# A transformer block on one core: the gated delta rule's preparation split anew over the engines, and projections started on four output tiles at once instead of two

### Which function is being tuned?

```python
# gated delta rule, per head and direction, chunks of the sequence
decay = exp(where(incl, g[i] - g[j], -inf))
tmat  = eye + where(strict, (k*beta) @ k.T * decay, 0)
u, w  = triangular_solve(tmat, [v*beta, k*beta*exp(g)])
qk    = (q @ k.T) * decay
for each chunk:
    v_new = u - w @ state
    o     = (q*exp(g)) @ state + qk @ v_new
    state = state * exp(g_last) + (k*exp(g_last - g)).T @ v_new

# closing norms and the projections behind them
x = x + rms_norm(y @ w_out, g_mix_post)
q = rms_norm(x, g_cross_pre) @ w_cq            # "cq": 8 output tiles of 128
x = x + rms_norm(cross(q, mem) @ w_co, g_cross_post)
h = rms_norm(x, g_ffn_pre) @ w_gate_up         # "gu": 44 output tiles of 128
x = x + rms_norm(swiglu(h) @ w_down, g_ffn_post)
```

### What does the change do?

For the closing of out_2 and co: the leads of the first four following weight chunks are made ahead, in further places of their own, instead of two. cq and gu begin with four output tiles (`project_four`), the fourth one input tile behind the others. The norm's squares are summed on VectorE, and TensorE makes one product with the ones for the whole sum. The lead of the third out_2 chunk is made during the recurrent steps, that of the fourth after the first tile's evacuation, and that of the sixth cq or gu chunk after the root. In the gated rule, the copies of the squares go from ScalarE to GpSimd, the transposes of the squares follow their chunk at once, TensorE starts the memory's keys without the wait for the last gates and runs 6 filler products behind the values, half of the near corners goes from VectorE to ScalarE, and the second half of the far corners is written inside the first recurrent step. The diff, cut:

```diff
...
@@ -347,7 +348,9 @@
                     conv_tmp[:, :], qe_2[:, :])[k]
 
 
-        LEAD_SPOTS = {SPLIT_AT[name] + n: (name, n) for name in ("proj0", "proj1", "ab_2", "out_2", "cq", "gu") for n in range(2)}
+        LEAD_SPOTS = {SPLIT_AT[name] + n: (name, n) for name in ("proj0", "proj1", "ab_2", "out_2", "cq", "gu")
+                      for n in range({"out_2": 3, "cq": 4, "gu": 4}.get(name, 2))}
+        FURTHER_SPOTS = {"cq": (16 * LAT, 14 * LAT), "gu": (16 * LAT, 18 * LAT)}
         X_SPLITS = {"proj0": 0, "out0": KT, "proj1": KT + 1, "out1": 2 * KT + 1, "ab_2": 2 * KT + 2,
                     "out_2": 3 * KT + 2, "cq": 3 * KT + 6, "gu": 4 * KT + 6, "down": 5 * KT + 6}
         MIX_ORDER = [0, 1, 4, 5, 6, 7, 2, 3]
@@ -381,8 +384,13 @@
                 return work_flat[:, 3 * TOK:3 * TOK + CHUNK]
             if m not in LEAD_SPOTS:
                 return scratch[:, CHUNK * (m % 2):CHUNK * (m % 2 + 1)]
+            if LEAD_SPOTS[m] == ("out_2", 2):
+                return more_2
             if LEAD_SPOTS[m][0] == "out_2":
                 return xn[:, CHUNK * LEAD_SPOTS[m][1]:CHUNK * (LEAD_SPOTS[m][1] + 1)]
+            if LEAD_SPOTS[m][1] >= 2:
+                spot_at = FURTHER_SPOTS[LEAD_SPOTS[m][0]][LEAD_SPOTS[m][1] - 2]
+                return flat[:, spot_at:spot_at + CHUNK]
             spot_at = {"proj0": 4 * TOK, "proj1": 4 * TOK, "ab_2": 22 * LAT + N_CONST2 + 2 * KT * CTX + 4 * LAT, "cq": 22 * LAT + N_CONST2 + 2 * KT * CTX,
                        "gu": 22 * LAT + N_CONST2 + 2 * KT * CTX}[LEAD_SPOTS[m][0]] + CHUNK * LEAD_SPOTS[m][1]
             return flat[:, spot_at:spot_at + CHUNK]
...
@@ -407,9 +416,9 @@
         conv_y = [state_flat[:, 0:LAT], qe_2[:, 0:LAT]]
         l2_square, l2_root = o_dn[:, 0:2], o_dn[:, 2:4]
         squares = lambda n: o_dn[:, 0:2] if n in (N_CROSS_PRE, N_CROSS_POST, N_FFN_PRE) else sq
-        SUMMED = (N_LAYER0, N_LAYER1, N_MEM, N_FINAL, N_MIX_PRE, N_MIX_POST, N_CROSS_POST, N_FFN_POST)
+        SUMMED = (N_LAYER0, N_LAYER1, N_MEM, N_FINAL, N_MIX_PRE, N_MIX_POST, N_CROSS_PRE, N_CROSS_POST, N_FFN_PRE, N_FFN_POST)
         summed = lambda n: KT - 2 if n == N_LAYER1 else KT - 1
-        square_sum = lambda n: o_dn[:, 2] if n == N_CROSS_POST else work[:, 6]
+        square_sum = lambda n: o_dn[:, 2] if n == N_CROSS_POST else o_dn[:, 3] if n in ROOT_LATE else work[:, 6]
         up_2 = conv_y
 
         def mix2_lead(k):
@@ -517,12 +526,15 @@
         GATE_TILE, CUM_TILE, ROPE_TILE = 2, 5, 2
         dn_g_ps, dn_g_used, dn_e_ready, dn_kq_ps, dn_x, dn_tok_ps, dn_tok = (
             sem(n) for n in ("dn_g_ps", "dn_g_used", "dn_e_ready", "dn_kq_ps", "dn_x", "dn_tok_ps", "dn_tok"))
-        dn_grown, dn_qg, dn_qk_ready = sem("dn_grown"), sem("dn_qg"), sem("dn_qk_ready")
+        dn_grown, dn_qg = sem("dn_grown"), sem("dn_qg")
+        tri_copied = dn_qk_ready = sem("dn_by_pool")
         dn_y_ps, dn_y, dn_z_ps, dn_t = (sem(n) for n in ("dn_y_ps", "dn_y", "dn_z_ps", "dn_t"))
         tri_placed, tri_turned = sem("tri_placed"), sem("tri_turned")
         TRI_COPIED, TRI_TURNED = NLAT * len(SQUARE), NLAT * len(SQUARE)
+        QK_READY = TRI_COPIED + 2 * NLAT
+        CORNERS_OUT = 2
         TRI_READY = [TRI_TURNED + 2 + len(SQUARE) * (n + 1) for n in range(2)]
-        TRI_SET = [TRI_COPIED + 2 + len(SQUARE) * (n + 1) for n in range(2)]
+        TRI_SET = [2 + len(SQUARE) * (n + 1) for n in range(2)]
         dn_p_ps, dn_p, dn_c_ps, dn_c, dn_r = (sem(n) for n in ("dn_p_ps", "dn_p", "dn_c_ps", "dn_c", "dn_r"))
         dn_ks_ps, dn_rhs_ready, dn_v_ps, dn_v, dn_v_end, dn_s_ps, dn_s, dn_o_ps, dn_o = (
             sem(n) for n in ("dn_ks_ps", "dn_rhs_ready", "dn_v_ps", "dn_v", "dn_v_end", "dn_s_ps", "dn_s", "dn_o_ps", "dn_o"))
@@ -593,7 +605,7 @@
                     if stage == "proj1" and n - 1 in LEVEL_RESTS:
                         pool.wait_ge(w_split, m)
                     pool.wait_ge(w_lead_ready, m + 1)
-                    if n == 2 and stage in ("proj0", "proj1", "cq", "gu"):
+                    if n == 2 and stage in ("proj0", "proj1"):
                         pool.wait_ge(x_split, X_SPLITS[stage] + KT)
                     wt = w_home(stage, n)
                     pool.tensor_tensor(as_r(wt), wt, as_r(w_lead(m)).bitcast(F32), ALU.subtract).then_inc(w_split, 1)
@@ -661,6 +673,11 @@
                     grow = q_grow(0, c) if d == 0 else dn_grow(n)
                     ins = pool.tensor_tensor(q_grow(d, c), grow, q, ALU.mult).then_inc(dn_qg, 1)
                 pool.wait_ge(dn_qg, DN_GROWN[n])
+                u = dn_unit(0, c)
+                pool.wait_ge(dn_x, 2 * n + 1)
+                for run in SQUARE:
+                    pool.tensor_copy(tri_pack[run, 4 * u:4 * u + 4, :], dn_lower(u)[run, :, run]).then_inc(tri_copied, 1)
+                pool.wait_ge(tri_copied, len(SQUARE) * (n + 1))
             pool.wait_ge(dn_x, 2 * NLAT)
             pool.wait_ge(tri_turned, TRI_READY[1])
             for n, c in enumerate(DN_CHUNKS):
...
@@ -1132,13 +1149,6 @@
                     act.activation(p, p, ACT.Exp, bias=neg_max2[:, one], accum_out=row_sum2[:, one]).then_inc(w_exp, 1)
                 act.activation(win_stat(sink_e, n), win_stat(sink_e, n), ACT.Exp).then_inc(w_exp, 1)
 
-            def squares_copied(n):
-
-                u = dn_unit(0, DN_CHUNKS[n])
-                act.wait_ge(dn_x, 2 * n + 1)
-                for run in SQUARE:
-                    act.activation(tri_pack[run, 4 * u:4 * u + 4, :], dn_lower(u)[run, :, run], ACT.Copy).then_inc(tri_placed, 1)
-
             logs_and_exps()
             for n, c in enumerate(DN_CHUNKS):
                 for d in range(2):
@@ -1162,9 +1172,6 @@
                 act.wait_ge(dn_tok_ps, n + 1)
                 act.activation(k_tok_2(c), by_head(dn_bank(6)), ACT.Copy)
                 act.activation(v_tok_2(c), by_head(dn_bank(7)), ACT.Copy).then_inc(dn_tok, 1)
-                if n:
-                    squares_copied(n - 1)
-            squares_copied(NLAT - 1)
             for n in range(KT):
                 act.wait_ge(chunk_used, PLAN["ck"] + n + 1)
                 act.activation(key_c[:, n, :], key_bank(n), ACT.Copy).then_inc(evacuated, 1)
...
@@ -1183,6 +1190,15 @@
             for n in range(2):
                 act.wait_ge(dn_p_ps, n + 1)
                 act.activation(dn_corner(n), dn_bank(6 + n), ACT.Copy, scale=-1.0).then_inc(dn_p, 1)
+            act.wait_ge(dn_t, 4)
+            lo = HALF[0]
+            for s in (2, 3):
+                for d in range(2):
+                    u, c = dn_unit(d, s), chunk_at(d, s)
+                    for hd in range(4):
+                        ins = act.activation(dn_lower(u)[lo, hd, lo], by_head2(dn_inv_t(u // 2), s)[lo, hd, :], ACT.Copy,
+                                             scale=beta[lo, c, 4 * d + hd:4 * d + hd + 1])
+                    ins.then_inc(dn_p, 1)
             for s in range(NLAT):
                 for d in range(2):
                     if s < NLAT - 1:
@@ -1194,6 +1210,9 @@
                     act.activation(dn_vn(d), by_head(dn_bank(2 + d)), ACT.Copy).then_inc(dn_v, 1)
                 if s == 1:
                     weight_leads("out_2", 0, 2)
+                if s == 2:
+                    act.wait_ge(dn_s_ps, 6)
+                    weight_leads("out_2", 2)
             act.wait_ge(dn_o, 2 * NLAT)
             for n in range(5):
                 if n < 4:
@@ -1210,23 +1229,29 @@
             def closed(stage, n, chunks, following=None):
 
                 for t in range(KT):
-                    leads_after(stage, t, following)
+                    if t >= KT - 2:
+                        weight_leads(following, 2 * (t - KT + 2), 2)
+                    elif stage != "out_2" or t >= 2:
+                        leads_after(stage, t)
                     evacuate(stage, t, PLAN[stage] + chunks * (t + 1), LAT, y_2[:, t, :])
                     square(n, t, y_2[:, t, :], LAT)
+                    if stage == "out_2" and t == 0:
+                        weight_leads(stage, 3)
                 mean_root(n, LAT)
 
             def gained_leads(n, gain, before, stage):
 
-                weight_leads(stage, 2)
                 for k in range(KT):
                     act.wait_ge(x_ready, before + k + 1)
                     act.activation(as_r(lead_tile(k)[:, 0:LAT]), x_2[:, k, :], ACT.Copy, scale=prm[gain][:, k:k + 1]).then_inc(norm_lead, 1)
                     square(n, k, x_2[:, k, :], LAT)
+                weight_leads(stage, 4)
                 mean_root(n, LAT)
+                weight_leads(stage, 5)
 
             closed("out_2", N_MIX_POST, 1, "cq")
             gained_leads(N_CROSS_PRE, "g_cross_pre", 0, "cq")
-            for t in range(1, KT):
+            for t in range(4, KT):
                 leads_after("cq", t, "co")
             for m in range(len(CROSS) + 2):
                 if m >= 2:
@@ -1244,7 +1269,7 @@
             closed("co", N_CROSS_POST, 1, "gu")
             gained_leads(N_FFN_PRE, "g_ffn_pre", KT, "gu")
```

(123 more changed lines are left out.)

### What does the profiler show before the change?

How to read it: one execution, slowest core, us unless ns; L and a number is a source line. 1 busy time by engine, 2 the same in 40 slices (tenths; PEclk the granted TensorE clock), 3 DMA queues, 4 the chain that set the end, 5 groups by cost and what they waited for, 6 DMA issues and landing times.

```text
span 1709.3 us, 29087 instructions
## 1 busy us (share of the span) xinstructions
PE 1642.2 (96%) x11962; PEld 1337.4 (78%) x11962; DVE 790.8 (46%) x1490; ACT 711.1 (42%) x1113; POOL 584.0 (34%) x312
## 2 busy tenths in 40 slices
PE   6999999999999999999999999999999999999997
PEld 3788888877878877778777768877787788888886
DVE  3201264645350266555767388863352644444013
ACT  5325313355354434363536877234334422222322
POOL 1122313165223222373034301523344244444442
PEclk9999999999999999999999999999999999999999
DMA  9444311130122121302322201202202122222322
GB/s 356 161 166 148 124 39 51 41 134 2 62 86 87 66 82 56 134 26 87 117 85 89 84 14 58 68 6 95 74 26 99 62 99 94 93 97 99 111 99 74
DMA packets 43852, 151.68 MB, mean 89 GB/s; under 512 B 4560, under 2 KB 7888, under 8 KB 43600
## 3 DMA queue, kind: packets, MB, share of 16 engines
q1 hardware_dynamic: 40176, 140.76, 23.4%
q10 hardware_dynamic: 3552, 9.13, 1.5%
HBM read 145.67 MB, written 4.19 MB: 88 GB/s over the span
## 4 chain that ended last, share of the span: by engine, by line
PE 85%; DVE 7%; ACT 4%; issue 2%; DMA 1%; SPq 0%; POOL 0%; DVEq 0%; ACTq 0%
PE wide_ps L1969 57%; PE wide_ps L2026 4%; DMA ring<-weights 1%; PE pair_ps L2299 1%; PE duo_ps L2328 1%; PE wide_ps L2285 1%; PE wide_ps L2044 1%; PE duo_ps L2066 1%; PE pair_ps L2092 1%; PE duo_ps L2757 1%; PE wide_ps L2482 1%; PE wide_ps L2738 1%; PE wide_ps L1991 1%; PE wide_ps L2160 1%; DVE proj L1356 1%
## 5 line engine op out<-in xcount | busy, mean ns | idle before, releaser
L599 POOL TENSOR_TENSOR ring_r<-ring,scratch_r 128x1024 fp32r<-128x1024 f32 x168 | 410.6, 2445 | 898.3 <-ACT scratch_r L779 829.4
L1969 PE MATMUL wide_ps<-xn_r,scratch_r 128*128 128x512 f32 x1272 | 467.2, 367 | 0.0
L1969 PE MATMUL wide_ps<-work_r,scratch_r 128*128 128x512 f32 (+1 forms) x1109 | 423.6, 382 | 0.3 <-ACT proj L763 0.2
L1969 PE MATMUL wide_ps<-work_r,ring_r 128*128 128x512 f32 (+1 forms) x1109 | 408.1, 368 | 0.0
L779 ACT ACTIVATE scratch_r<-ring 128x1024 fp32r<-128x1024 f32 x174 | 184.0, 1058 | 488.8 <-PE wide_ps L1969 429.0
L1969 PEld LDWEIGHTS wide_ps<-xn_r,scratch_r 128*128 128x128 f32 x1272 | 239.4, 188 | 43.7 <-issue 5.1
L1969 PEld LDWEIGHTS wide_ps<-work_r,scratch_r 128*128 128x128 f32 x1109 | 208.6, 188 | 46.1 <-issue 5.3
L1969 PEld LDWEIGHTS wide_ps<-work_r,ring_r 128*128 128x128 f32 x1109 | 208.3, 188 | 36.1
L1969 PE MATMUL wide_ps<-proj_r,scratch_r 128*128 128x512 f32 x634 | 212.0, 379 | 0.0
L1969 PEld LDWEIGHTS wide_ps<-proj_r,scratch_r 128*128 128x128 f32 x634 | 119.0, 188 | 22.8 <-ACT xn L763 0.4
L763 ACT ACTIVATE proj<-wide_ps 128x512 f32<-128x512 f32 (+1 forms) x78 | 53.7, 688 | 180.5 <-PE wide_ps L1969 175.2
(11 more groups left out here) (484 smaller groups left out, 2793.4 us busy)
## 6 DMA issues: line engine op xcount, KB each, us to landing
ring<-weights SPq DMA_DIRECT2D x254, 512.0 KB, 3.3
h<-tokens SPq DMA_DIRECT2D x4, 768.0 KB, 10.1
h<-tokens ACTq DMA_DIRECT2D x1, 3072.0 KB, 10.5
out<-h ACTq DMA_DIRECT2D x1, 2048.0 KB, 7.3
h<-out ACTq DMA_DIRECT2D x1, 2048.0 KB, 8.6
out<-h SPq DMA_DIRECT2D x16, 128.0 KB, 1.8
proj<-weights SPq DMA_DIRECT2D x2, 512.0 KB, 14.6
h<-mem ACTq DMA_DIRECT2D x1, 1024.0 KB, 12.4
```

Of the source, the lines that this page charges most:

```text
L599: pool.tensor_tensor(as_r(wt), wt, as_r(w_lead(m)).bitcast(F32), ALU.subtract).then_inc(w_split, 1)
L1969: last = pe.matmul(bank[:, a:b], wt[:, cols], as_r(x[:, a:b]), start=n == 0 and p == 0, stop=n == len(k_order) - 1 and p == 2)
```

### How fast was the old version?

| | before |
|---|---|
| median of 3 runs | 1710.9 us (1710.51 to 1712.51) |
| profiled execution | 1711.04 us, span 1709.3 us |
| TensorE matmul busy | 1642.2 us, 96% |
| VectorE busy | 790.8 us, 46% |
| ScalarE busy | 711.1 us, 42% |
| GpSimd busy | 584.0 us, 34% |
| share of the chain that ended last | PE 85%, DVE 7%, ACT 4%, issue 2%, DMA 1% |

### What did the forecast say?

With TensorE busy for 96% of the span, work taken off it and stretches where the chain leaves it were what counts. The terms 13 + 2.5 + 3 + 1.5 = 20 us gave 1691 us, range 1686 to 1697 us.

### Faster or slower?

The kernel now needs 1.2% less time.

The changed kernel takes 1691.63 us (median, 1690.35 to 1692.36), the kernel before 1711.1 us on the same chips; the ratio is 0.9883 with a 95% interval of 0.9871 to 0.9895, so 19.5 us or 1.2% faster. The page of the profile after shows the same picture as before, with 9.4 us less of TensorE's products and a span that is 18.9 us shorter.

What follows compares the result with a forecast made beforehand.

Steps and rivals of the forecast that it cites:

- The prediction's balance: Starts of cq and gu: four tiles give TensorE 2.76 us per input tile, VectorE about 2.6 us, so TensorE sets the pace.
- The term for the two starts: Starts of cq and gu: 7 us each, 14 together, less about 1 us for a weight's late rest, so 13 us.
- The ones products: Starts of cq and gu: one ones product of eight stays, removing 7 x 0.86 = 6.0 us in each.
- The early start: Starts of cq and gu: TensorE starts about 1 us earlier, on leads, no longer waiting for a square.
- The loss where a weight's rest comes late: Starts of cq and gu: about 1 us lost from their 14 us together.
- The term for the preparation of the gated rule: Ahead of the solve: 1.3 us of transposes and 2 us of copies leave the chain, about 1 us returns; counted 2.5 us.
- that loss: Gated rule's preparation: filler products may end after the solve; with GpSimd's copies beside VectorE they give back about 1 us.
- The term for the corners: Gated rule: half the near corners, 2 us, to ScalarE, as many far ones behind the first recurrent product; 3 us together.
- The term for the output closing: Output closing: a subtraction slowed to 2.71 us by GpSimd's weight rest, which moves earlier; 2 us, of which 1.5 counted.
- The way to a slower kernel: Closings wait for the fourth chunk, VectorE needs 5 us per input tile: 14 us lost, 1725 us; chance of slower 0.02.

### Why was the prediction right, and which terms were off?

**The main cause.** The kernel is faster by 19.5 us. Most of that comes from the starts of cq and gu: TensorE paces them and no longer does seven of the eight products with the ones in each, while four output tiles give it enough other work that VectorE, which took over the sums, does not become the pacer. The two starts give 12.0 of the 19 us between the traces (6.6 in cq, 5.4 in gu), and with the starts alone put back the kernel took 1704.28 us, 12.65 us more. The rest is 5.1 us in the gated rule and 2.0 us in the output closing.

The sum came out at 20 us in part by luck: two of its four terms were too large, by 1.8 us together, and two too small, by 0.8 us.

**Both halves are needed.** cq, from VectorE's first scaling to its last evacuation, took 54.3 us before and 47.7 us with the change. With four tiles but a ones product per input tile it took 54.2 us: TensorE then has 3.6 us of work per input tile and no waits. With one ones product but two tiles it took 53.8 us: TensorE has 1.4 us of work per input tile, and VectorE's four operations take 2.53 us. The prediction's balance, 2.76 us of TensorE's work per input tile against about 2.6 us of VectorE's, is what the chain showed (2.75 and 2.53 us).

A ones product of 512 columns takes 0.86 us, a product of the rounded type of the same size 0.23 us (1.81 us for eight). The Trainium skill, "FP8 and Floating Point Precision", section "TensorE Precision Notes", says that a true float32 product makes four passes through the array; the ratio of 3.8 in this trace agrees.

**The term for the two starts, 13 us, was 1 us too large.** The traces give 12.0 us; the 12.65 us between the medians include 0.5 us that the kernel before also took more in that comparison. The ones products, 6.0 us a stage, were right. The early start, on an input's lead before its rest is there, was counted at 1 us a stage and gave 0.6 us in cq: the first products on a rest came 4.1 us after VectorE's first scaling, and before the change the first products of these tiles came after 4.5 us. The loss where a weight's rest comes late was right in size, 1.4 us against 1, and sits in gu alone. The chain of waits of the changed kernel (start us, us, what) tells how it comes about:

```profile
1336.42 3.35 DMA ring<-weights
...
1339.80 1.06 ACT scratch_r L796
...
1340.88 1.28 ACT L1276
...
1342.18 0.64 ACT proj L1276
...
1345.74 0.51 issue
1346.25 1.05 ACT scratch_r L796
...
1347.37 2.39 POOL ring_r L611
```

The four tiles release their ring places nearly together, at their end, so the sixth chunk lands only then (3.35 us). ScalarE makes its lead at 1339.80, then loads a table (1.28 us) and computes two silus, the second of which waits for VectorE; only behind that, at 1346.25, comes the seventh chunk's lead. cq has no silu, and no such wait. That the order on ScalarE is the cause was read from the chain and not tried.

**The term for the preparation of the gated rule, 2.5 us, was too large: 1.7 us.** It was counted from 3.3 us of transposes and copies off the chain, less about 1 us that GpSimd's copies and the filler products give back, which makes 2.3 us and not 2.5. 1.7 us is how much sooner the inverse was ready (1096.0 before, 1094.6 after, and 0.35 us of shift ahead of it). The solve began 2.5 us sooner, not 3.3: with ScalarE relieved, VectorE paces the chunks at about 5.0 us each, transposes included. Of that the chain lost 0.8 us, since TensorE was still at the filler when the first solved squares were there; the prediction had named that loss. With the filler left out, the stretch from the solve's last transposing to the inverse took 16.7 us instead of 17.5, the same as before the change. The kernel as a whole took 1692.9 us in the median then, no less than with it, so whether the filler pays its 0.8 us back elsewhere was not settled.

**The term for the corners, 3 us, was right: 3.3 us.** Half of the near corners went to ScalarE, half of the far ones behind the first recurrent product. With the corners back on VectorE the stretch behind the inverse took 8.3 us, with the change 5.0 us, and that kernel took 1693.85 us; a difference of 2.2 us between medians is near their spread, so the stretch is the evidence. ScalarE's share and the late half stay hidden: the recurrent steps take 29.1 us with the change, 29.2 us before.

**The term for the output closing, 1.5 us, was a little small: 2.0 us.** It stood for moving GpSimd's work on the third out_2 chunk away from VectorE's subtractions. With the lead of that chunk made late again, one of VectorE's subtractions took 2.37 us instead of 0.69 beside GpSimd's 2.23 us, and the stretch grew from 17.2 to 20.1 us: 1.7 us for the subtraction and 1.3 us for slower products behind it. The kernel took 1693.34 us, by the medians alone too near to tell. The subtraction ended 0.55 us after GpSimd's did, as if it had begun to work only then. The Trainium skill, "SBUF — State Buffer", section "SBUF: two separate sides", states that VectorE and GpSimd share one pair of ports as an exclusive lock, and that a VectorE operation with two SBUF inputs is blocked by a GpSimd operation that reads SBUF until it ends; the trace agrees. In the changed kernel GpSimd works at that chunk's rest from 1120.92 us for 2.0 us, where VectorE adds a PSUM input to an SBUF one: two such additions took 1.30 us together, as in the kernel before, where GpSimd stood idle beside them.

**The way to a slower kernel did not come.** It needed the closings to wait for the fourth chunk and VectorE's four operations to take twice their time, 5 us per input tile; they took 2.53. ScalarE did wait 1.29 us for the fourth chunk to land, but its lead was done 0.88 us before TensorE released the evacuation of the last tile before cq. And GpSimd was idle from 1181.1 to 1201.7 us, until VectorE was at its last operations on cq's inputs.

### What carries over to other kernels?

Where one engine waits for inputs step by step, write down the work per step of every engine that takes part, and move work only together with what keeps the balance: here taking the reductions off TensorE gave 0.5 us alone, widening the step gave nothing alone, and both gave 6.6 us. GpSimd's work is better placed where VectorE has one input in PSUM than where it subtracts two SBUF tiles: here the first cost VectorE nothing, the second 1.7 us. A longer step releases its buffers in a bunch, so look at what the first loads behind it have to pass; here that was read from a chain and not tried. And before two medians 1 or 2 us apart are compared, look at the granted clock of each execution.

### What did the runs show of the hardware that was not expected?

The same stall of TensorE can cost its clock or not. In the kernel before, a wait of 2.9 us at 1145.5 us and one of 0.9 us behind it left the granted clock at 1.00 in every stretch up to 1185 us (stretch, length, busy time of each engine with instructions, granted clock, DMA share, GB/s):

```profile
1145.30:1148.50 3.20, 0.26 (x3) 0.02 (x1) 3.17 (x3) 0.00 (x0) 2.57 (x1) 1.00 0.00 0
```

With the lead of the third out_2 chunk made late again, a wait of 2.6 us and one of 0.9 us were followed by a granted clock of 0.50, the lower of the two levels (1.2 GHz), from 1143.4 to 1146.3 us and of 0.61 until 1150.0 us: six products took 2.92 us instead of 1.65, and the six tiles behind them 34.05 us instead of 32.95, 2.4 us in all, more than the 1.7 us that the late subtraction itself cost. The Trainium skill, "TensorE: Matmul & The Clock Gate", section "What's actually happening", says that where a change of the clock falls varies with the chip's own count of time, which does not restart with the kernel. No run here shows that count, but waits of nearly one length with different outcomes agree with it.

The start of the kernel shows the same, and it is most of the spread between executions. The same group of TensorE's products begins at 32.15 us both in the changed kernel's trace and in the one with the late lead. In the first the granted clock is 0.50 from 32 to 36 us, and a group of 12 products takes 3.37 us; in the second it stays at 1.00, and the group takes 2.30 us. By 112 us the second execution is 2.3 us ahead (110.19 against 112.51 us), with nothing changed in that part of the kernel.
